# Stick-breaking attention: both heads of a pair in one job, pairs in one stream

**Trace summary.** The page is one execution under the profiler, slowest core; times in us unless marked ns, Lnnn a source line. Parts: engine busy times, 40 slices in busy tenths (PEclk is TensorE's granted clock), DMA queues, the critical chain, the costliest instruction groups (busy, mean ns, idle before and its releaser), DMA issues. The chain is left out here.

```text
span 3720.5 us, 48818 instructions
## 1 busy us (share of the span) xinstructions
PE 3348.8 (90%) x16719; PEld 2852.6 (77%) x16719; DVE 2517.4 (68%) x6029; ACT 1100.5 (30%) x2170; POOL 1810.8 (49%) x1506
## 2 busy tenths in 40 slices
PE   4998778899989989999998999959999987989888
PEld 4998644444779989999998888857887765767776
DVE  4921765344338988777774677639887778989895
ACT  2322233334322211111112222214433334333333
POOL 4881077400041003777771688867888872333320
PEclk9999878798889999999999999989999998999999
DMA  4794079500349235555556899979999989999995
GB/s 174 295 350 189 15 241 315 205 1 1 119 184 406 78 125 172 172 172 172 172 172 204 318 359 341 351 273 372 365 351 355 350 312 355 398 392 400 390 371 177
DMA packets 291089, 945.44 MB, mean 254 GB/s; under 512 B 55456, under 2 KB 156960, under 8 KB 232000
## 3 DMA queue, kind: packets, MB, share of 16 engines
q1 hardware_dynamic: 186240, 457.68, 34.9%
q0 software_dynamic: 102912, 478.63, 34.5%
q10 hardware_dynamic: 1728, 6.49, 0.4%
HBM read 742.76 MB, written 199.45 MB: 253 GB/s over the span
## 5 line engine op out<-in xcount | busy, mean ns | idle before, releaser
L1585 POOL DMA_INDIRECT scratch_gates<-routes_merged,routes_at x768 | 935.0, 1217 | 591.8 <-DVE mixed L1806 321.8
L2034 PE MATMUL val_acc<-n_hi 128*128 128x512 f32 x1536 | 615.9, 401 | 136.5 <-DVE n_lo L2069 132.7
L2036 PE MATMUL val_acc<-n_hi,n_lo 128*128 128x512 f32 x1536 | 608.4, 396 | 0.0
L2035 PE MATMUL val_acc<-n_lo,n_hi 128*128 128x512 f32 x1536 | 608.4, 396 | 0.0
L1632 POOL DMA_INDIRECT sparse_rows<-in_uv_rows,routes_at x256 | 378.5, 1479 | 459.7 <-DVE mixed L1666 342.7
L1643 DVE CUSTOM_DVE_ANT_0 sparse_rows<-sparse_rows,mixed 128x1024 f32<-128x1024 f32 x288 | 351.6, 1223 | 199.6 <-DMA sparse_rows<-in_uv_rows,routes_at 165.3
L2034 PEld LDWEIGHTS val_acc<-n_hi 128*128 128x128 f32 x1536 | 294.5, 192 | 228.8 <-DVE n_lo L2058 149.0
L122 PE MATMUL route_hidden<-n_hi,route_u_both 128*128 128x384 f32 x1280 | 432.6, 338 | 11.4 <-DMA route_u_both<-scratch_u_split 11.4
L123 PE MATMUL route_hidden<-n_lo,route_u_both 128*128 128x384 f32 x1280 | 434.2, 339 | 0.0
L124 PE MATMUL route_hidden<-n_hi,route_u_both 128*128 128x384 f32 x1280 | 432.9, 338 | 0.0
L1666 DVE SCALAR_TENSOR_TENSOR mixed<-sparse_rows,sparse_coef,mixed 128x1024 f32<-128x1024 f32 x288 | 364.6, 1283 | 9.8 <-ACT sparse_coef L1657 9.6
(11 more groups left out here) (293 smaller groups left out, 6305.7 us busy)
## 6 DMA issues: line engine op xcount, KB each, us to landing
val_v_raw<-in_v_rows SPq DMA_DIRECT2D x256, 512.0 KB, 7.2
route_u_both<-scratch_u_split SPq DMA_DIRECT2D x80, 1024.0 KB
scratch_gates<-mixed POOLq DMA_DIRECT2D x96, 512.0 KB, 51.6
val_gate<-scratch_gates SPq DMA_DIRECT2D x256, 192.0 KB, 7.9
val_coef<-scratch_hidden SPq DMA_DIRECT2D x256, 192.0 KB
scratch_u_split<-inproj_u_both POOLq DMA_DIRECT2D x40, 1024.0 KB, 5.1
scratch_u_split<-sb_u_both POOLq DMA_DIRECT2D x40, 1024.0 KB, 5.2
scratch_hidden<-route_hidden_out SPq DMA_DIRECT2D x160, 192.0 KB
```

Source lines behind the costliest of these rows:

```text
L1585: pool.indirect_dma_start(self.t["gates"].rearrange("c r (l o) -> (c r l) o", o=1), bass.IndirectOffsetOnAxis(ap=self.routes.at[:, i, slot ...
L2034: nc.tensor.matmul(out, c_hi[:, s, tok], v_hi[:, s, to], start=(j == 0), stop=False)
L2035: nc.tensor.matmul(out, c_hi[:, s, tok], v_lo[:, s, to], start=False, stop=False)
L2036: last = nc.tensor.matmul(out, c_lo[:, s, tok], v_hi[:, s, to], start=False, stop=(j == KEYS - 1))
```

**Starting point.**

| what | value |
|---|---|
| time, median of 3 runs | 3716.87 us (3714.58 to 3726.5) |
| the profiled execution, span | 3720.5 us |
| TensorE busy over the span | 3348.8 us (90%) |
| VectorE, ScalarE, GpSimd busy over the span | 2517.4, 1100.5, 1810.8 us |
| attention stage, from and to | 484 to 948 us of the span |

**Reference program.**

```python
def stick_breaking(q, k, v, q_pos, k_pos):
    f32 = jnp.float32
    z = jnp.einsum('bqhd,bkhd->bhqk', q.astype(f32), k.astype(f32)) * SB_SCALE
    mask = k_pos[None, :] < q_pos[:, None]
    log_1m = jnp.where(mask, jax.nn.log_sigmoid(-z), 0.0)
    after = lax.cumsum(log_1m, axis=3, reverse=True) - log_1m
    w = jnp.where(mask, jnp.exp(jax.nn.log_sigmoid(z) + after), 0.0)
    return jnp.einsum('bhqk,bkhd->bqhd', w, v.astype(f32)).astype(v.dtype)
```

**Modification.** A job now covers both heads, so a pair is 14 jobs: 12 prompt jobs, one new and one past. Scores of the two heads are two matmuls in a row, on partitions 0 to 63 and 64 to 127, into two neighbouring banks; the value products are two matmuls in a row into the two halves of the output's partitions. VectorE and ScalarE take both heads in one instruction. Three double banks hold scores. The new and the past job stand third and sixth in a pair; all 56 jobs follow each other in one unrolled stream, and the next pair's queries are scaled and its values turned in steps 9 to 11 of the pair before. The running sums move into space that the convolution has left.

```diff
+    def wide(self, tile, slot):
+
+        if self.kind == "prompt":
+            return tile[:, slot, :, self.lo:]
+        if self.kind == "new":
+            return tile[:SAMPLE, slot, 0, :2 * SAMPLE]
+        return tile[:, slot].rearrange("p h q -> p (h q)")
+
+
+ZS = 3
+JN = 14
+NEW_AT, PAST_AT, TURN_AT = 2, 5, 9
...
-        e, softplus, weight = sb("e", [P, 4, QW]), sb("softplus", [P, 4, QW]), sb("weight", [P, 4, QW])
-        later = sb("later", [P, 2, 2, QW])
+        e, softplus, weight = sb("e", [P, 2, 2, QW]), sb("softplus", [P, 2, 2, QW]), sb("weight", [P, 2, 2, QW])
...
-        z = ps("z", [P, 4, QW])
-        o = ps("o", [P, 2, QW])
-        spare = ps("spare", [P, 2, 4, P])
+        z = ps("z", [P, ZS, 2, QW])
+        o = ps("o", [P, QW])
+        spare = ps("spare", [P, 4, P])
...
+                for s in range(total + 4):
+                    if s < total:
+                        tile = jobs[s].wide(e, jobs[s].slot)
+                        act.wait_ge(clipped, s + 1)
+                        nc.scalar.activation(tile, tile, ACT.Exp).then_inc(exp_done, 1)
+                        act.wait_ge(exp_done, s + 1)
+                        nc.scalar.activation(tile, tile, ACT.Ln, bias=1.0).then_inc(log_done, 1)
+                    if s >= 4 and (jobs[s - 4].kind == "past" or jobs[s - 4].kind == "prompt" and jobs[s - 4].j == 0):
+                        copy_out(jobs[s - 4])
+                    if 2 <= s < total + 2:
+                        job = jobs[s - 2]
+                        act.wait_ge(sums_ready, job.g + 1)
+                        if job.g >= 2:
+                            act.wait_ge(pv_done, job.g - 1)
+                        nc.scalar.activation(job.wide(weight, job.slot), job.wide(z, job.zs), ACT.Exp).then_inc(w_ready, 1)
+                    p, at = s // JN + 1, s % JN - TURN_AT
+                    if p < PAIRS and 0 <= at < 3:
+                        if at == 0:
+                            scale_q(p)
+                        copy_v(p, at)
...
-                def scores(p, u, job):
-                    pe.wait_ge(w_ready, JN * p + job.n + 1)
...
+                def scores(job):
+                    u = job.u
+                    if job.g % JN == 0:
+                        pe.wait_ge(scaled, 3 * job.p + 3)
+                    if job.g >= ZS:
+                        pe.wait_ge(w_ready, job.g - ZS + 1)
                     if job.kind == "prompt":
-                        hp = slice(HD * job.h, HD * job.h + HD)
-                        last = nc.tensor.matmul(z[:, job.slot, job.cols], k[hp, u, job.j * P:job.j * P + P],
-                                                q[hp, u, job.qb * QW + job.lo:job.qb * QW + QW],
+                        for h in range(2):
+                            hp = slice(HD * h, HD * h + HD)
+                            last = nc.tensor.matmul(z[:, job.zs, h, job.lo:], k[hp, u, job.j * P:job.j * P + P],
+                                                    q[hp, u, job.qb * QW + job.lo:job.qb * QW + QW],
+                                                    start=True, stop=True, skip_group_check=True)
...
-                        hp = slice(HD * job.h, HD * job.h + HD)
-                        last = nc.tensor.matmul(o[hp, job.qb, job.cols], v_rows[:, job.j, hp], weight[:, job.slot, job.cols],
-                                                start=(job.step == 0), stop=(job.j == 0), skip_group_check=True)
+                        for h in range(2):
+                            hp = slice(HD * h, HD * h + HD)
+                            last = nc.tensor.matmul(o[hp, job.lo:], v_rows[:, u, job.j, hp], weight[:, job.slot, h, job.lo:],
+                                                    start=(job.step == 0), stop=(job.j == 0), skip_group_check=True)
...
-                with pe.Fori(0, PAIRS // 2) as i:
-                    for u in range(2):
-                        pair(2 * i + u, u)
+                for part in range(3):
+                    turn_v(0, part)
+                pe.wait_ge(v_copied, 3)
+                for s in range(total + 3):
+                    if s < total:
+                        scores(jobs[s])
+                    if 2 <= s < total + 2:
+                        suffix_sums(jobs[s - 2])
+                    if s >= 3:
+                        outputs(jobs[s - 3])
+                    p, at = s // JN + 1, s % JN - TURN_AT
+                    if p < PAIRS and 0 <= at < 3:
+                        turn_v(p, at)
```

More of the change, by code:

```diff
@@ L757, with __init__ @@
 class Job:
[L765 to L780, removed]
+    def __init__(self, kind, g, p, qb=0, j=0, turn=0):
+        self.kind, self.g, self.p, self.u, self.qb, self.j, self.turn = kind, g, p, p % 2, qb, j, turn
+        self.zs, self.slot = g % ZS, g % 2
+        self.keys = SAMPLE if kind == "new" else P
+        self.step = 4 * qb + 3 - j
+        self.diag = kind == "prompt" and self.step < 4
+        self.lo = max(0, j - 4 * qb) * P if kind == "prompt" else 0
+        self.t_lo = self.lo + P if self.diag else self.lo
+        self.first = slice(self.lo, self.lo + P)
+    def wide(self, tile, slot):
[7 more added lines that the diff above has]
+NEW_AT, PAST_AT, TURN_AT = 2, 5, 9
 def attention_jobs():
     jobs = []
[L785 to L791, removed]
+    for p in range(PAIRS):
+        prompts = [(qb, j) for qb in range(PROMPT // QW) for j in range(4 * qb + 3, -1, -1)]
+        for n in range(JN):
+            if n in (NEW_AT, PAST_AT):
+                jobs.append(Job("new" if n == NEW_AT else "past", len(jobs), p))
+            else:
+                qb, j = prompts.pop(0)
+                jobs.append(Job("prompt", len(jobs), p, qb, j, turn=p * 12 + 11 - len(prompts)))
     return jobs
@@ L871, in _, with scale_q @@
             def _(act):
-                credit(act, pv_done, 4)
                 act.wait_ge(cleared, 1)
                 act.preload_act_table_set("natural_log_exp_and_others")
[L876 to L892, removed]
+                def scale_q(p):
+                    u = p % 2
+                    act.wait_ge(landed[u], 80 * (p // 2) + 80)
                     for h in range(2):
@@ L897, in pair @@
                     nc.scalar.activation(q[:, u, :PROMPT], q[:, u, :PROMPT], ACT.Copy, scale=HD ** -0.5).then_inc(scaled, 1)
[L898 to L914, removed]
@@ L916, in _, with copy_v, copy_out @@
-                with act.Fori(0, PAIRS // 2) as i:
-                    for u in range(2):
-                        pair(2 * i + u, u)
+                def copy_v(p, part):
+                    lo, hi = PARTS[part]
+                    n = P if part < 2 else SAMPLE
+                    act.wait_ge(v_turned, 3 * p + part + 1)
+                    nc.scalar.activation(v_rows[:n, p % 2, lo:hi, :], spare[:n, :hi - lo, :], ACT.Copy).then_inc(v_copied, 1)
+                def copy_out(job):
+                    act.wait_ge(pv_done, job.g + 1)
+                    if job.kind == "prompt":
+                        to, src = slice(job.qb * QW, job.qb * QW + QW), o[:]
+                    else:
+                        to, src = SL, spare[:, 0, :SAMPLE]
+                    nc.scalar.activation(mixed[:, job.p + 4, to], src, ACT.Copy).then_inc(o_copied, 1)
@@ L922, in _ @@
                 pe.wait_ge(const_landed, 48)
[L923 to L937, removed]
@@ L939, in scores, with turn_v @@
-                def scores(p, u, job):
-                    pe.wait_ge(w_ready, JN * p + job.n + 1)
-                    if job.kind == "prompt":
-                        hp = slice(HD * job.h, HD * job.h + HD)
-                        last = nc.tensor.matmul(z[:, job.slot, job.cols], k[hp, u, job.j * P:job.j * P + P],
-                                                q[hp, u, job.qb * QW + job.lo:job.qb * QW + QW],
+                def turn_v(p, part):
+                    u, (lo, hi) = p % 2, PARTS[part]
+                    if part == 0:
+                        pe.wait_ge(landed[u], 80 * (p // 2) + 80)
+                        if p:
+                            pe.wait_ge(o_copied, 3 * p - 1)
+                    else:
+                        pe.wait_ge(v_copied, 3 * p + part)
+                    for b in range(lo, hi):
+                        n = tokens_of(b)
+                        last = nc.tensor.transpose(spare[:n, b - lo, :], v[:, u, b * P:b * P + n], consts["ident"][:])
+                    last.then_inc(v_turned, 1)
@@ L945, in scores @@
                                                 start=True, stop=True, skip_group_check=True)
                     else:
[L947 to L950, removed]
+                        for b in range(PB):
+                            last = nc.tensor.matmul(z[:, job.zs, b // 8, b % 8 * 64:b % 8 * 64 + 64], past_k[:, u, b * P:b * P + P],
+                                                    q_diag[:, u], start=(b % 8 == 0), stop=True, skip_group_check=True)
@@ L951, in scores @@
                     last.then_inc(z_ready, 1)
```

(158 more changed lines are left out.)

49 lines of the change are left out of this document (21 added, 28 removed).

**Forecast.** The prediction took TensorE to bound the attention stage, busy 424 of 464 us. Joins 27, overlap 30 and clock 13 us summed to 70 us saved, giving 3647 us, with 3595 to 3695 as the range.

**After the run.** The edit saved 2.6% of the run time.

The changed kernel took 3626.27 us (median of 4 runs, 3617.78 to 3627.81) against 3717.86 us for the kernel before (median of 4) on the same chip. The medians differ by 91.6 us; the ratio on record, 0.9742 with a 95% interval of 0.972 to 0.9764, makes it about 96 us (0.0258 x 3718; 88 to 104 by the interval). The prediction said 3647 us and 3595 to 3695.

What follows compares the result with a forecast made beforehand.

Steps and rivals of the forecast that it cites:

- the joins between pairs: Attention stage, where one pair ends and the next begins: 8 to 10 us saved at each of three, 27 us.
- overlapping matmuls: Two heads' scores and value products on different halves: overlap for a quarter of their time, 47 us, of which 30 kept.
- a better clock: TensorE's granted clock in the attention stage: fewer stalls keep it up a little more, 13 us.
- the loop through ScalarE: Scores, clip, exponential, logarithm, weights and hand-overs of one wide job, before its score slot is free: about 6.4 us.
- The chain of small additions: Additions over the cached blocks: expected to stay, so only 8 to 10 us of a 12.13 us gap counted per join.
- The rival: Halves don't overlap, shorter ring stops TensorE 0.8 us a job: 45 us lost against 27, about 3735 us; slower: chance 0.06.

**Why the prediction was right, and which of its terms were not.**

The time moved the way and about as far as forecast: 3626 us for a predicted 3647. The forecast of about 70 us was a sum of three terms: 27 us for the joins between pairs, 30 us for overlapping matmuls, 13 us for a better clock. The overlap was priced too low, the price of the joins was drawn from the wrong engine, and a share of the gain that no term had came on top. The stage got 100.2 us shorter. Undone one after the other, the joins and the order of jobs gave back 18.6 us of that, the overlap 46.7, and 34.9 us stayed.

**The main cause is that matmuls of the two heads now run at the same time on different halves of TensorE.** The scores use row halves, the value products column halves. In the changed kernel the score and value lines are busy 46.2 and 42.7 us with 192 records each. When both heads were put on the same half, head 0's matmuls made twice in place of head 1's, they were busy 79.3 and 74.0 us, the kernel was 48 us slower, and the attention stage 56 us longer. With a pair drained before the next begins in both kernels, the overlap was worth 64 us of time and 61 of stage; with the new and past jobs at the end of the pair as well, 48 and 47. The measured gain is about 96 us, so this is about half of it or more. The Trainium skill, "TensorEngine Tiling (Array Packing)", under "Key Properties", says that different tiles can execute in parallel. The trace agrees: 1.13 us for the scores of both heads, 1.12 for one head before.

**The term for the overlap was too small.** It assumed that neighbours on different halves hide a quarter of 187 us and that a third of that is lost again because only three score slots are used in turn. The runs show 64 of 153 us hidden: the second head's scores cost 0.01 us more than one head's. The estimate of the loop through ScalarE (6.4 us for a job of 512 columns) was also too long: the job took 5.96 us. Clip, exponential, logarithm and weights took 1.23, 1.06, 1.06 and 1.02 us, as estimated, but scores only 1.05 from start to start where 1.5 stood, and TensorE waited 0.20 us a job for the weights.

**The missing share: wide jobs, and a loop that no longer turns.** Without overlap, with a pair drained before the next and the new and past jobs at its end, the kernel was still 48 us faster than before (ratio 0.9872, 0.9847 to 0.9896) and its stage 34.9 us shorter. Two things can be read from the timelines. First, two narrow jobs of 512 columns took 7.94 us of TensorE, one wide job without overlap 7.40. Between matmuls of its own shape one of 512 columns takes 0.86 us, and 0.95 to 1.05 in the narrow job; a wide job changes the shape three times, two narrow ones six times, at about 0.18 us a change ((3.97 - 4 x 0.86) / 3). 0.54 us over 48 prompt jobs is 26 us, an estimate that takes every one of them as a job of 512 columns. The Trainium skill, "TensorEngine Tiling (Array Packing)", under "Key Properties", says that a change of tiling mode drains TensorE. The price of a change here fits that, though no run shows a drain by itself. Second, where the loop over pairs turned in the kernel before, TensorE stood idle for 9.87 us with nothing in the profile to wait for; the kernel before with TensorE's order alone changed, which keeps the loop, has 8.4 us of it, and no unrolled kernel has any. The two make about 36 us beside the 34.9. No run put the loop or the narrow jobs back alone, and that kernel also keeps the early turning of the values and fewer instructions on VectorE and ScalarE (its 187.70 and 151.54 us busy against 224.87 and 171.44), so this share is read from the timelines and not isolated.

**The joins were priced by the wrong engine.** The prediction took VectorE's gap of 12.13 us at one join, kept 8 to 10 us of it for each of three, and counted 27 us. In that gap TensorE was working through the sums and products of the cached blocks, which have to be done in any case: busy 11.3 of the 12.5 us from 593.0 to 605.5. Of the three joins two took TensorE 2.5 and 2.6 us from the last value products to the next scores, and the one where the loop turned 12.2. Draining each pair again cost 5.9 us of stage and the old order of jobs another 12.7, of which 10.0 us are the same matmuls running slower: the granted clock of the stage fell from 0.88 to 0.85. The time of the kernel did not change measurably with either (ratios 0.9739 and 0.9743 against 0.9742, each good to 0.2 to 0.35%); without the overlap the drain alone cost 14 us, and drain and old order together nothing. That 5.9, 12.7 and the loop's 9.87 (told above) add up to 28.5 us, near the 27 of the prediction, is luck: it had neither the loop nor the clock in this term. The chain of small additions stays, as the prediction said, and makes TensorE wait 9.0 us in all, 5.89 at the longest; behind that wait the granted clock was 0.50 from 617.80 to 625.00 us, and a pair of records that takes 1.12 us elsewhere took 2.07.

**The clock rose as forecast but can't be priced alone.** The granted clock of the stage went from 0.83 to 0.88. It was 0.88 without the overlap as well and 0.85 with the old order of jobs, and no run changed it by itself. So the 13 us of this term are neither shown nor refuted.

**The rival did not come.** The prediction's way to a slower kernel was that the halves don't overlap and that three score slots stop TensorE for 0.8 us a job. Even without overlap the wide jobs were faster than before, 7.40 against 7.94 us. But how far the sums run behind the scores does matter. In the kernel before, with TensorE's order alone changed so that two jobs' scores stand side by side, the lines fell to 59.1 and 47.4 us and TensorE was busy 56 us less. The stage gained only 17.9 us, because TensorE then waited 40.5 us for VectorE's running sums (16.3 before) and 16.4 us for the chain of small additions (10.1 before).

What stays open: the stage of one profile grew by 18.6 us when pairs were drained again and the old order of jobs came back, and this did not show in the times, which leave room for up to some 15 us. How the 34.9 us of the missing share divide is open too.

**What to carry to other kernels.**

When two small matmuls use different row halves or column halves of TensorE, put one right behind the other in its stream: here it took an order, not a new instruction, and the second one was nearly free. Look afterwards at what waits: here the gain came through with the sums two wide jobs behind the scores, and most of it was lost with the sums one unit of two narrow jobs behind. Price a drain by what the bottleneck engine loses in it, its idle time and its lower clock, and not by another engine's gap. Look at every join, not at one: one of three cost TensorE almost five times the others. Count changes of matmul shape as work.

**What was not expected of the hardware.**

- Two f32 matmuls on different halves overlapped almost wholly: 1.13 us for 4 records of scores and 1.08 us for 4 of value products, against 1.98 and 1.93 us on one half. The value products did so although both heads write columns of the same PSUM tile, one head to partitions 0 to 63 and the other to 64 to 127.
- A change of matmul shape cost about 0.18 us, an estimate: 0.86 us from start to start for 512 columns without it, 3.97 us for four matmuls with three changes.
- Where the loop over pairs turned, TensorE stood idle for 4.23 and 5.64 us with no releaser in the profile, the second time in the middle of a row of transposes.
- After a wait of 5.89 us TensorE's granted clock was 0.50 for the next 7.2 us, and two records that took 1.12 us took 2.07.
